# Hybrid encoder layer on eight cores: input tiles from two issuing engines, eight PSUM banks in the up stage, four up units begun together, later score steps

## The chip, the cores and the metric

The kernel runs on the 8 cores of one Trainium2 chip. The time is the device time of one execution in microseconds, that of the slowest core. Cores 0 to 3 lie on one die, cores 4 to 7 on the other. Every core has a TensorE (PE), a VectorE (DVE), a ScalarE (ACT), a GpSimd (POOL) and a SyncE (SP); DMAs are issued by SP and ACT, each with a queue of its own, and run on 16 DMA engines.

## The reference

One layer of a streaming encoder over 1024 prompt rows and 8 groups of 16 sample rows, width 1024:

```
xn  = RMSNorm(x);  p = xn @ w_in       # B, C, x, q k v, z, beta, alpha, gate_a, gate_b
y_a = (B * conv3(C * x)) @ w_a_out
o   = gated delta rule over q, k, v (4 heads of 128), RMSNorm, * silu(z);  y_b = o @ w_b_out
h   = x + (sigmoid(gate_a) * y_a + sigmoid(gate_b) * y_b) @ w_o
f   = square(relu(RMSNorm(h) @ w_up)) @ w_down      # 1024 -> 4096 -> 1024
y   = RMSNorm(h + f)
```

The states of the convolutions and of the delta rule are outputs too.

## The kernel before

Every core owns 128 prompt rows and 16 sample rows (144 columns, as features lie on the partitions), and computes keys and values of all 1024 prompt rows that can come before them. So the eight cores run the same program on different rows and read the same weights. There are no exchanges between cores. All matmuls of the front and of the last stages use a split into a rounded part (`hi`) and a remainder (`lo`): ACT casts the rounded part, DVE or POOL subtracts it, and TensorE multiplies hi by hi, hi by lo and lo by hi.

A list of steps, `STEPS` from `plan()` (L178 to L262), is written out by hand; every engine walks it in the same order and runs the steps that it has a function for. Nothing is reordered at run time: an engine that waits holds up all that stands behind it.

**Front** (up to about 45 us). SP issues x: the first 348 columns of tile 0 (L575), the rest of tile 0 (L576), tiles 1 to 7 (L578), then the second key weights and the table. ACT issues the vectors (L1072), the first 256 columns of the first key weights (L1073, semaphore `kv_first`), the gate weights (L1074, `w8_in`) and the rest of the first key weights (L1075, `kvw_in[0]`). Then ACT, in `front` (L1071 to L1108), casts the first weights, scales tile 0 in two parts and tile 1, casts the rest of the weights (L1097) and the gate weights, and goes on with a tile and a square in turn. DVE forms the remainders (L1392). TensorE warms up with `N_WARM` wide matmuls (L674), and then for each tile k does nine products for the first key unit and six for the gates (L670 to L698); tile 2 needs the rest of the weights.

**Units.** `UNITS` (L78 to L116) lists 28 input and mixer units of 128 or 256 output features, and then 8 units `wo`, 32 units `up` and 8 units `dn` of four parts each; a unit's weights are 512 KB. A unit's result goes to one PSUM bank of 512 columns, `bank_of(job)` (L518), and the wait at L955 holds TensorE until the bank's former user has been read (`released`, L521). `OP_AFTER` (L73) says after how many units the two score steps stand (`op`, L889): a decay matmul, which ACT exponentiates, and a score matmul, which DVE multiplies with it (L1639). The steps take two banks of the rotation, as jobs `decay` and `score`. They stand at the end of the triangular solve, a chain of small DVE instructions, from which a pipeline over nine chunks follows (`e1` to `e8`), with units in between.

**Last stages.** For `wo`, `up` and `dn`, weights come into a ring of 4 slots, loaded by SP as soon as a slot's remainder has been formed. ACT casts them (L1274), and DVE, or POOL for every third unit, subtracts (L1672, L1898), into 6 split buffers, each step `AHEAD` = 5 units ahead of the unit itself. A unit has 16 products: for each of 8 k-tiles, hi by 288 columns (L996) and lo by 144 (L997). `EARLY` (L141) lets the first units of a stage run a part of their k-tiles before the stage's last inputs exist: for `up`, three units begin with k-tiles 0 to 5, and each then does its last two. A tile of `up`'s input is formed from a `wo` unit by DVE (L1739, L1741), ACT (L1338) and DVE again (L1681, `hs_lo`). Every `up` unit is emptied by ACT (L1333, `lo_part`), DVE (L1749, `up_sum`, which releases the bank, and L1753, `hidden_sq`), ACT (L1342) and POOL (L1944, `hid_lo`). `hidden_sq` has three buffers: the fourth waits for POOL. The `dn` unit 0 takes hidden tiles 24 to 31 in its fourth part.

Of the kernel before, what the change touches and what calls it, by code (L numbers as in the profile page):

```python
# [33 lines left out]
KD = D // P  # L34
# [13 lines left out]
TF = FF // P  # L48
# [21 lines left out]
V_END = V_DT + H  # L70


OP_AFTER = (19, 21)  # L73
N_WARM = 4

# [38 lines left out]
UNITS, JOBS = _unit_list()  # L116
# [10 lines left out]
N_FOUR = 16  # L127
# [10 lines left out]

TICK_STEPS = (("e8", 4), ("e4", 3), ("e5", 3), ("e2", 1), ("e6", 3), ("e1", 0), ("e7", 3), ("e3", 2))

EARLY = {"wo": (2, 6), "up": (3, 6)}  # L141

NSPLIT, AHEAD = 6, 5
NA = 5
# [8 lines left out]
KV_CUT = 2 * P  # L153
# [7 lines left out]
N_SET = 10  # L161
LAG_S = dict(TICK_STEPS)["e8"]
MIX_JOB = JOBS.index(("wo", 0))
N_MIX = next(n for n, u in enumerate(UNITS) if u[0] == "wo")


# [98 lines left out]
def build():  # L265
    nc = bass.Bass("TRN2", target_bir_lowering=False)
    dram = lambda name, shape, kind: nc.dram_tensor(name, shape, F32, kind=kind).ap()
    x_t = dram("x_t", (P, KD, NX), "ExternalInput")
    w_kv = dram("w_kv", (KV, P, D), "ExternalInput")
# [52 lines left out]
    low, up = con[:, C_LOW:C_LOW + P], con[:, C_UP:C_UP + P]  # L322
# [27 lines left out]
    x_raw = at("x_raw", r_y, KD, NX)  # L350
# [8 lines left out]
    kvw = at("kv_raw", r_wr, 2, D)  # L359
# [102 lines left out]
    x_in = [sem(f"x_in{k}") for k in range(KD)]  # L462
    con_in, gate_in, res_in, state_in = (sem(n) for n in ("con_in", "gate_in", "res_in", "state_in"))
    kvw_in = [sem("kvw_in0"), sem("kvw_in1")]
    kv_first, w8_in, x_first, warmed = sem("kv_first"), sem("w8_in"), sem("x_first"), sem("warmed")
# [49 lines left out]
    cols = lambda c: slice(c * P, c * P + rows(c))  # L515
    ocols = lambda e: slice(0, P) if e == 0 else slice(P, OWN)

    bank_of = lambda job: job % 2 if N_FOUR <= job < MIX_JOB else job % 4  # L518

    READER = ("ga", "gb", "q", "c", "decay")  # L520
    released, n_act, n_dve = [], 0, 0  # L521
# [39 lines left out]
    with ps_es, nc.Block() as block:  # L561
        @block.sync
        def _(sp):
# [9 lines left out]
                sp.dma_start(kvw[:, f % 2, :], w_kv[f]).then_inc(kvw_in[f % 2], 16)  # L573

            sp.dma_start(x_raw[:, 0, 0:X_CUT], x_t[:, 0, 0:X_CUT]).then_inc(x_first, 16)  # L575
            sp.dma_start(x_raw[:, 0, X_CUT:NX], x_t[:, 0, X_CUT:NX]).then_inc(x_in[0], 16)  # L576
            for k in range(1, KD):
                sp.dma_start(x_raw[:, k, :], x_t[:, k, :]).then_inc(x_in[k], 16)  # L578
            load_kv(1)
            sp.dma_start(con[:, :], table).then_inc(gate_in, 16)  # L580
# [65 lines left out]
        def _(pe):  # L646
# [332 lines left out]
            def split_products(n, kind, i, part, bank, k0, k1):  # L979
                hi, lo = sw_hi[(n - N_MIX) % NSPLIT], sw_lo[(n - N_MIX) % NSPLIT]  # L980
                for k in range(k0, k1):
                    if kind == "wo":
                        x = mixc[:, k, :, :]
                        if i == 0:
                            pe.wait_ge(mix_lo, k // 2 + 1)
                    elif kind == "up":
                        x = hsc[:, k, :, :]
                        if i == 0:
                            pe.wait_ge(hs_lo, k + 1)
                    else:  # L990
                        x = hidc[:, 8 * part + k, :, :]
                        if i == 0:
                            pe.wait_ge(hid_lo, 8 * part + k + 1)
                    w = slice(k * P, (k + 1) * P)
                    first, last = k == 0 and part == 0, k == KD - 1 and (kind != "dn" or part == 3)
                    whole = lambda: mm(ps[:, bank, 0:2 * OWN], hi[:, w], x, start=first, stop=last)  # L996
                    rest = lambda: mm(ps[:, bank, 0:OWN], lo[:, w], x[:, 0, :], start=False, stop=False, skip_group_check=True)  # L997

                    for product in (rest, whole) if last else (whole, rest):
                        done = product()  # L1000
                return done

            def split_unit(n, kind, i, part, bank):

                pe.wait_ge(*lo_at[n])
                hi, lo = sw_hi[(n - N_MIX) % NSPLIT], sw_lo[(n - N_MIX) % NSPLIT]
                if kind in EARLY and i < EARLY[kind][0]:

                    together, early = EARLY[kind]
                    split_products(n, kind, i, part, bank, 0, early)  # L1010
                    if i == together - 1:
                        for m in range(n - i, n + 1):
                            split_products(m, kind, UNITS[m][1], 0, bank_of(UNITS[m][3]), early, KD).then_inc(unit_done, 1)
                else:
                    split_products(n, kind, i, part, bank, 0, KD).then_inc(unit_done, 1)
                if kind == "dn" and i == 0 and part == 0:

                    pe.wait_ge(h_folded, 3)
                    mm(ps[:, 4, 0:OWN], ones, hsq[:, 0, :], start=True, stop=True).then_inc(mlp_ssq, 1)
                if kind == "dn" and part == 3 and i == KD - 1:  # L1020

                    pe.wait_ge(hf_folded, KD - 2)
                    mm(ps[:, 5, 0:1], hfsum[:, 0:P], ones[:, 0:1], start=True, stop=False)
                    mm(ps[0:SLEN, 7, 0:1], hfsum[:, P:OWN], ones[:, 0:1], start=True, stop=False)
# [30 lines left out]
        def _(act):  # L1055
# [14 lines left out]

            def front():  # L1071
                nc.scalar.dma_start(vec[:, :], vectors).then_inc(con_in, 16)  # L1072
                nc.scalar.dma_start(kvw[:, 0, 0:KV_CUT], w_kv[0, :, 0:KV_CUT]).then_inc(kv_first, 16)  # L1073
                nc.scalar.dma_start(w8[:, :, :], w_gate).then_inc(w8_in, 16)  # L1074
                nc.scalar.dma_start(kvw[:, 0, KV_CUT:D], w_kv[0, :, KV_CUT:D]).then_inc(kvw_in[0], 16)  # L1075
                act.wait_ge(set_up, 1)
                nc.scalar.mul(warm[:, :], halfs[:, 0:2], 1.0)

                def square(k):
                    fn(squares[:, k, :], x_raw[:, k, :], ACT.Square).then_inc(sq_done, 1)  # L1080

                def scaled(k, a, b):
                    nc.scalar.mul(x_hi[:, k, a:b], x_raw[:, k, a:b], vec[:, V_G1 + k:V_G1 + k + 1]).then_inc(x_hi_done, 1)

                act.wait_ge(kv_first, 16)
                nc.scalar.copy(kvw_hi[:, 0, 0:KV_CUT], kvw[:, 0, 0:KV_CUT]).then_inc(kvw_hi_done, 1)
                act.wait_ge(con_in, 16)
                act.wait_ge(x_first, 16)
                scaled(0, 0, X_CUT)
                act.wait_ge(x_in[0], 16)  # L1090
                scaled(0, X_CUT, NX)
                for k in range(1, KD):
                    act.wait_ge(x_in[k], 16)
                    scaled(k, 0, NX)
                    if k == 1:
                        act.wait_ge(kvw_in[0], 16)
                        nc.scalar.copy(kvw_hi[:, 0, KV_CUT:D], kvw[:, 0, KV_CUT:D]).then_inc(kvw_hi_done, 1)  # L1097
                        act.wait_ge(w8_in, 16)
                        act.wait_ge(warmed, 1)
                        nc.scalar.copy(w8c[:, :, 0:2 * H], w8[:, :, :]).then_inc(w8_hi, 1)  # L1100
                    elif k < KD - 1:
                        square(k - 2)
                square(KD - 3)
                split_kv(1)
                for k in (KD - 2, KD - 1):
                    square(k)
                for g in range(3):
                    gates_off(g)  # L1108
# [177 lines left out]
            def unit(n):  # L1286
# [36 lines left out]
                elif kind in ("wo", "up") or part == 3:  # L1323

                    m = job - MIX_JOB

# [685 lines left out]
```

## Time and profile before

| what | value |
| --- | --- |
| median of 3 runs | 470.09 us (469.48 to 494.76) |
| profiled execution | 467.43 us |
| its span, slowest core (core 2) | 465.9 us; all cores 459.4 to 465.9 us |
| PE busy | 435.3 us (93%), 3515 matmuls |
| DVE, ACT, POOL busy | 313.1, 223.7, 155.4 us |
| DMA | 72.35 MB, mean 155 GB/s |
| chain that ended last | PE 48%, DVE 20%, issue 9%, DMA 8%, ACT 6%, POOL 5% |

A PE that is busy 93% of the span is near its end only where it is the last to be ready; the chain of waits tells in which stretch that is so. In the chain, TensorE's first key units (L653) stand with 19%, the input units (L976) with 7%, and in the last stages it is the weights' DMA (6%), POOL's `hidden` (4%), DVE's `hidden_sq` (4%) and DVE's `w_lo` (3%). The profiled execution lies 2.66 us below the median of the runs.

### The profile page before, as it was taken

The numbers are of one execution on the slowest core, as the hardware profiler recorded it, in microseconds if no ns is written. First come the engines' busy times: TensorE is split into PE (matmuls) and PEld (weight loads), VectorE is DVE, ScalarE is ACT, GpSimd is POOL, SyncE is SP. The second block draws the span as 40 slices with busy tenths as digits, with TensorE's granted clock in tenths as the row PEclk, the third lists the DMA queues.
The fourth block names the chain that finished last, engine by engine and source line by source line (L and its number), as shares of the span: only waits on it lengthen the run. The fifth ranks groups of instructions, "written<-read, shape, count | busy, mean of one in ns | idle before, by whom it ended". The sixth has DMA issues, their size and how long they took to land.

```text
span 465.9 us, 10611 instructions; the slowest of 8 cores (459.4 to 465.9 us)
## 1 busy us (share of the span) xinstructions
PE 435.3 (93%) x3515; PEld 415.8 (89%) x3515; DVE 313.1 (67%) x593; ACT 223.7 (48%) x518; POOL 155.4 (33%) x193
## 2 busy tenths in 40 slices
PE   5999999999999997999999998998989999989985
PEld 2998999999999996998888878998979999989985
DVE  1794876799867786354553558685887777856762
ACT  3870424477674421433435162365656766554641
POOL 1001010212211568750000001043788776446361
PEclk9898999999999999899999999997999999998998
DMA  7911011110323985343212455676756777767741
GB/s 201 317 63 47 0 46 46 46 46 2 137 82 103 288 268 191 137 152 122 91 48 93 173 195 179 185 260 195 227 192 220 269 254 239 224 212 224 250 137 51
DMA packets 22064, 72.35 MB, mean 155 GB/s; under 512 B 2936, under 2 KB 4476, under 8 KB 22012
## 3 DMA queue, kind: packets, MB, share of 16 engines
q1 hardware_dynamic: 21292, 70.84, 46.2%
q10 hardware_dynamic: 720, 0.85, 0.7%
q8 instruction: 29, 0.48, 0.4%
q14 instruction: 23, 0.19, 0.1%
HBM read 70.51 MB, written 1.17 MB: 154 GB/s over the span
## 4 chain that ended last, share of the span: by engine, by line
PE 48%; DVE 20%; issue 9%; DMA 8%; ACT 6%; POOL 5%; DVEq 1%; ACTq 1%; POOLq 0%; SPq 0%
PE ps L653 19%; PE ps L976 7%; DMA w_ring<-w_units 6%; POOL hidden L1944 4%; DVE hidden_sq L1753 4%; DVE w_lo L1672 3%; DVE inv_part L1563 3%; DVE inv_rows L1565 2%; DMA kv_raw<-w_kv 2%; ACT w_hi L1274 2%; PE ps L874 2%; PE ps L859 2%; PE ps L886 2%; PE ps L996 2%; PE ps L776 2%
## 5 line engine op out<-in xcount | busy, mean ns | idle before, releaser
L1274 ACT CAST w_hi<-w_ring 128x1024 fp32r<-128x1024 f32 x67 | 69.9, 1047 | 16.2 <-DMA w_ring<-w_units 14.6
L1672 DVE TENSOR_TENSOR w_lo<-w_ring,w_hi 128x1024 fp32r<-128x1024 f32 x45 | 62.3, 1389 | 19.8 <-ACT w_hi L1274 19.8
L1898 POOL TENSOR_TENSOR w_lo<-w_ring,w_hi 128x1024 fp32r<-128x1024 f32 x22 | 53.2, 2419 | 66.1 <-ACT w_hi L1274 58.6
L996 PE MATMUL ps<-h_scaled,w_hi 128*128 128x288 f32 x256 | 67.0, 348 | 5.6 <-DVE up_sum L1749 4.0
L976 PE MATMUL ps<-xn,w_ring 128*128 128x144 f32 (+1 forms) x512 | 68.8, 292 | 3.2 <-DVE o_pt L1639 2.8
L996 PE MATMUL ps<-hidden,w_hi 128*128 128x288 f32 x256 | 65.2, 346 | 4.8 <-DVE w_lo L1672 3.1
L976 PEld LDWEIGHTS ps<-xn,w_ring 128*128 128x128 f32 x512 | 65.5, 193 | 4.1 <-issue 3.7
L653 PE MATMUL ps<-x_hi,kv_hi 128*128 128x348 f32 (+1 forms) x192 | 64.2, 334 | 3.8 <-DVE x_lo L1392 3.8
L653 PE MATMUL ps<-x_hi,kv_lo 128*128 128x348 f32 (+1 forms) x192 | 62.9, 328 | 0.0
L653 PE MATMUL ps<-x_lo,kv_hi 128*128 128x348 f32 (+1 forms) x192 | 62.8, 327 | 0.0
L997 PE MATMUL ps<-hidden,w_lo 128*128 128x144 f32 x256 | 58.5, 234 | 0.0
L997 PE MATMUL ps<-h_scaled,w_lo 128*128 128x144 f32 x256 | 56.3, 241 | 0.0
L996 PEld LDWEIGHTS ps<-h_scaled,w_hi 128*128 128x128 f32 x256 | 48.5, 197 | 7.0 <-issue 7.0
L996 PEld LDWEIGHTS ps<-hidden,w_hi 128*128 128x128 f32 x256 | 48.8, 193 | 5.8 <-issue 5.8
L997 PEld LDWEIGHTS ps<-hidden,w_lo 128*128 128x128 f32 x256 | 49.5, 195 | 0.0
L997 PEld LDWEIGHTS ps<-h_scaled,w_lo 128*128 128x128 f32 x256 | 49.1, 199 | 0.0
L653 PEld LDWEIGHTS ps<-x_hi,kv_hi 128*128 128x128 f32 x192 | 37.2, 194 | 5.6 <-issue 5.5
L653 PEld LDWEIGHTS ps<-x_lo,kv_hi 128*128 128x128 f32 x192 | 37.2, 194 | 0.0
L653 PEld LDWEIGHTS ps<-x_hi,kv_lo 128*128 128x128 f32 x192 | 37.1, 193 | 0.0
L1515 DVE SCALAR_TENSOR_TENSOR acc<-pre,vec,acc 128x1043 f32<-128x1043 f32 x24 | 33.3, 1388 | 3.5 <-ACT acc L1144 1.6
L1944 POOL TENSOR_TENSOR hidden<-hidden_sq,hidden 128x144 fp32r<-128x144 f32 x32 | 28.6, 894 | 12.3 <-ACT hidden L1342 12.3
L1903 POOL TENSOR_TENSOR o_f<-o_v,minus_half 128x4 f32<-128x4 f32 (+1 forms) x2 | 2.0, 1002 | 76.9 <-DVE o_v L1654 76.9
(283 smaller groups left out, 798.7 us busy)
## 6 DMA issues: line engine op xcount, KB each, us to landing
w_ring<-w_units SPq DMA_DIRECT2D x107, 512.0 KB, 4.5
x_raw<-x_t SPq DMA_DIRECT2D x7, 520.0 KB, 13.4
kv_raw<-w_kv SPq DMA_DIRECT2D x7, 512.0 KB, 3.4
w_over_a<-w_units SPq DMA_DIRECT2D x4, 512.0 KB, 5.3
kv_raw<-w_units SPq DMA_DIRECT2D x2, 512.0 KB, 4.0
x_res<-x_t SPq DMA_DIRECT2D x1, 576.0 KB, 4.8
w_over_hi<-w_units SPq DMA_DIRECT2D x1, 512.0 KB, 4.3
w_over_lo<-w_units SPq DMA_DIRECT2D x1, 512.0 KB, 5.8
```

The lines of the kernel that those rows point to most:

```text
L653: done = mm(ps[:, bank, 0:b - a], y[:, s, w], x[:, k, a:b], start=(k == 0 and n == 0), stop=(k == KD - 1 and n == 2))
L776: done = mm(ps[0:n, 5 + c % 2, h * P:h * P + n], kv[:, h, cols(c)], kv[:, h, cols(c)], start=True, stop=True)
L976: done = mm(ps[:, bank, 0:wide], w(k), xn[:, k, NOWN - wide:NOWN], start=(k == 0), stop=(k == KD - 1))
L996: whole = lambda: mm(ps[:, bank, 0:2 * OWN], hi[:, w], x, start=first, stop=last)
L997: rest = lambda: mm(ps[:, bank, 0:OWN], lo[:, w], x[:, 0, :], start=False, stop=False, skip_group_check=True)
L1274: nc.scalar.copy(sw_hi[m % NSPLIT][:, :], slot_of(n)).then_inc(hi_act, 1)
L1515: both(acc[:, :], pre[:, f % 2, w:w + wide], cw(H + f, w), acc[:, :], ALU.mult, ALU.add).then_inc(conv_done, 1)
L1563: solve_step(tensor(prod, inv_rows[:, j + 1:QP, j:j + 1].to_broadcast([P, n, j]), inv_rows[:, j:j + 1, 0:j].to_broadcast([P, n, j]), ALU.m ...
L1672: tensor(sw_lo[m][:, :], slot_of(n), sw_hi[m][:, :].bitcast(F32), ALU.subtract).then_inc(lo_dve, 1)
L1753: both(hid[:, i % 3, :], up_s[:, m, :], 0.0, up_s[:, m, :], ALU.max, ALU.mult).then_inc(sq_hid, 1)
L1898: tensor(sw_lo[m][:, :], slot_of(n), sw_hi[m][:, :].bitcast(F32), ALU.subtract).then_inc(lo_pool, 1)
L1944: tensor(hidc[:, f, 1, :], hid[:, f % 3, :], hidc[:, f, 0, :].bitcast(F32), ALU.subtract).then_inc(hid_lo, 1)
```

## The change

Five edits. Tiles 1, 3, 5 and 7 of x are issued by ACT, tiles 2, 4 and 6 by SP; the first part of the first key weights is issued by SP, right behind the first part of tile 0, and tile 1 takes its place on ACT. One warm-up matmul of four is dropped. Both score steps stand one unit later. The `up` units go through eight banks in place of four. Four `up` units, not three, begin together, with five k-tiles, not six, and then take the last three k-tiles in turn, a k-tile for all four before the next. One wait is added, for the bank in which the sum of squares of h is formed (bank 4, which an `up` unit now uses).

```diff
-OP_AFTER = (19, 21)
-N_WARM = 4
+OP_AFTER = (20, 22)
+N_WARM = 3
-EARLY = {"wo": (2, 6), "up": (3, 6)}
+EARLY = {"wo": (2, 6), "up": (4, 5)}
+UP_JOB = JOBS.index(("up", 0))
+UP_BANKS = (0, 1, 2, 4, 5, 6, 7, 3)
-    bank_of = lambda job: job % 2 if N_FOUR <= job < MIX_JOB else job % 4
+    bank_of = lambda job: (job % 2 if N_FOUR <= job < MIX_JOB else
+                           UP_BANKS[(job - UP_JOB) % 8] if UP_JOB <= job < UP_JOB + TF else job % 4)
             sp.dma_start(x_raw[:, 0, 0:X_CUT], x_t[:, 0, 0:X_CUT]).then_inc(x_first, 16)
+            sp.dma_start(kvw[:, 0, 0:KV_CUT], w_kv[0, :, 0:KV_CUT]).then_inc(kv_first, 16)
             sp.dma_start(x_raw[:, 0, X_CUT:NX], x_t[:, 0, X_CUT:NX]).then_inc(x_in[0], 16)
-            for k in range(1, KD):
+            for k in range(2, KD, 2):
                 sp.dma_start(x_raw[:, k, :], x_t[:, k, :]).then_inc(x_in[k], 16)
...
-                        for m in range(n - i, n + 1):
-                            split_products(m, kind, UNITS[m][1], 0, bank_of(UNITS[m][3]), early, KD).then_inc(unit_done, 1)
+                        for k in range(early, KD):
+                            for m in range(n - i, n + 1):
+                                done = split_products(m, kind, UNITS[m][1], 0, bank_of(UNITS[m][3]), k, k + 1)
+                                if k == KD - 1:
+                                    done.then_inc(unit_done, 1)
...
                     pe.wait_ge(h_folded, 3)
+                    pe.wait_ge(*released[max(m for m in range(job_of["dn", 0]) if bank_of(m) == 4)])
...
                 nc.scalar.dma_start(vec[:, :], vectors).then_inc(con_in, 16)
-                nc.scalar.dma_start(kvw[:, 0, 0:KV_CUT], w_kv[0, :, 0:KV_CUT]).then_inc(kv_first, 16)
+                nc.scalar.dma_start(x_raw[:, 1, :], x_t[:, 1, :]).then_inc(x_in[1], 16)
                 nc.scalar.dma_start(w8[:, :, :], w_gate).then_inc(w8_in, 16)
                 nc.scalar.dma_start(kvw[:, 0, KV_CUT:D], w_kv[0, :, KV_CUT:D]).then_inc(kvw_in[0], 16)
+                for k in range(3, KD, 2):
+                    nc.scalar.dma_start(x_raw[:, k, :], x_t[:, k, :]).then_inc(x_in[k], 16)
```

## Rows read from the trace of the kernel before

**Rows 1.** All cores of the profiled execution: span and mean granted clock.

```profile
core 2: 465.9 us, clock 0.974
```

**Rows 2.** What TensorE waited for on core 2: us in total, times, longest us.

```profile
PE ps L996 <- DVE up_sum L1749: 4.0, 7, 1.5
...
PE ps L653 <- DVE x_lo L1392: 3.8, 3, 3.2
...
PE ps L976 <- DVE o_pt L1639: 2.8, 1, 2.8
...
PE ps L996 <- DVE h_scaled L1681: 1.6, 1, 1.6
```

**Rows 3.** Early DMA issues, core 2: queue, number, KB, us to landing.

```profile
x_raw<-x_t SPq DMA_DIRECT2D x1, 520.0 KB, 8.7
...
x_raw<-x_t SPq DMA_DIRECT2D x1, 346.0 KB, 7.1
...
kv_raw<-w_kv ACTq DMA_DIRECT2D x1, 128.0 KB, 7.3
```

**Rows 4.** Windows of core 2: busy by engine, clock, DMA share, GB/s.

```profile
11.00:12.00 1.00, 0.61 (x4) 0.35 (x4) 0.56 (x2) 0.88 (x1) 0.00 (x0) 1.00 1.03 411
...
14.00:15.00 1.00, 1.00 (x5) 1.00 (x4) 0.43 (x1) 1.00 (x3) 0.00 (x0) 0.50 1.00 304
```

**Rows 5.** Front, core 2: timeline (start, duration), then a window as Rows 4.

```profile
1.50 0.42 SPq L576 DMA_DIRECT2D x_raw<-x_t  x1
...
1.97 5.85 SPq L578 DMA_DIRECT2D x_raw<-x_t  x7
...
13.63 0.83 ACT L1097 CAST kv_hi<-kv_raw 128x768 fp32r<-128x768 f32 x1 [1.75 <-DMA kv_raw<-w_kv]
...
17.23 0.40 PE L653 MATMUL ps<-x_hi,kv_hi 128*128 128x348 f32 x1 [0.23 <-DVE x_lo L1392]
...
17.20:36.30 19.10, 19.07 (x120) 19.10 (x121) 16.77 (x14) 14.55 (x17) 0.00 (x0) 1.00 0.39 136
```

**Rows 6.** Timeline around the two score steps, core 2.

```profile
183.87 2.25 PE L976 MATMUL ps<-xn,w_ring 128*128 128x148 f32 x16 [2.81 <-DVE o_pt L1639]
...
186.92 1.33 PE L912 MATMUL ps<-con,q_squares 128*128 128x1 f32 x16
...
188.55 3.42 PE L976 MATMUL ps<-xn,w_ring 128*128 128x148 f32 x16
...
192.87 0.16 DVE L1695 TENSOR_TENSOR u_pre<-ps,c_sb 128x16 f32<-128x16 f32 x1
```

**Rows 7.** Ten microseconds of the front on core 3, columns as in Rows 4.

```profile
10.00:20.00 10.00, 8.73 (x34) 8.09 (x35) 6.51 (x7) 7.83 (x10) 0.00 (x0) 0.66 0.98 326
```

**Rows 8.** Timeline at the start of the up stage, core 2.

```profile
323.06 0.28 ACT L1333 COPY lo_part<-ps 128x144 f32<-128x144 f32 x1 [2.22 <-PE ps L996]
```

**Rows 9.** The same place on core 0.

```profile
321.09 0.37 DVE L1681 SCALAR_TENSOR_TENSOR h_scaled<-h,vec,h_scaled 128x144 fp32r<-128x144 f32 x1 [0.62 <-ACT h_scaled L1338]
...
322.23 0.28 ACT L1333 COPY lo_part<-ps 128x144 f32<-128x144 f32 x1
...
322.33 2.38 POOL L1898 TENSOR_TENSOR w_lo<-w_ring,w_hi 128x1024 fp32r<-128x1024 f32 x1 [6.74 <-ACT w_hi L1274]
...
323.03 1.86 DVE L1753 SCALAR_TENSOR_TENSOR hidden_sq<-up_sum 128x144 f32<-128x144 f32 x1
```

**Rows 10.** Up stage, core 2: ScalarE's longest wait; two GpSimd instructions.

```profile
ACT hidden L1342 <- DVE hidden_sq L1753: 24.3, 31, 2.0
...
356.28 2.39 POOL L1898 TENSOR_TENSOR w_lo<-w_ring,w_hi 128x1024 fp32r<-128x1024 f32 x1 [0.26 <-ACT w_hi L1274]
...
362.70 2.39 POOL L1898 TENSOR_TENSOR w_lo<-w_ring,w_hi 128x1024 fp32r<-128x1024 f32 x1 [0.24 <-ACT w_hi L1274]
```

**Rows 11.** Timeline at the up stage's end, core 2.

```profile
386.55 0.37 PE L996 MATMUL ps<-hidden,w_hi 128*128 128x288 f32 x1 [0.43 <-POOL hidden L1944]
...
393.63 0.49 POOL L1944 TENSOR_TENSOR hidden<-hidden_sq,hidden 128x144 fp32r<-128x144 f32 x1 [0.88 <-ACT hidden L1342]
```

## The prediction

> **What bounds the kernel now.** The forecast is made for core 2, the slowest in the list of cores [rows 1]; with what lies around its span the profiled execution took 467.43 us, 2.66 below the median of 470.09, and I add that difference back at the end. The chain of waits, the second view, runs mostly through TensorE, so I read next what TensorE waited for. Four entries touch the change [rows 2]: 4.0 us for DVE's `up_sum` (a bank in the up stage), 3.8 for `x_lo` (the front), 2.8 for `o_pt` (the score steps), 1.6 for `h_scaled` (begin of the up stage). They add up to 12.2 us, the most that the edits aim at. The third view, the timelines, has to tell whether TensorE is the last to be ready where each of them stands.
>
> **x tiles and first weights (front): +0.3 us, from -0.5 to +1.5.** The two queues share the DMA engines: 128 KB of first weights land 7.3 us after issue, 346 KB of x in 7.1, though both are issued at the same time [rows 3, 5]. So what lands when goes by pairs, one DMA of each queue. Before, the pairs behind the small first one are (first weights, tile 0's second part), (gate weights, tile 1), (rest of the weights, tile 2). After, they are (tile 1, first weights), (gate weights, second part of tile 0), (rest of the weights, tile 2). Down to the end of the third pair the bytes are the same. So the rest of the weights lands when it did, ACT casts it from 13.63 [rows 5], and behind that stand the chopped gate weights, tile 2's `x_hi`, and its `x_lo`, until TensorE begins k-tile 2 at 17.23. From there to 36.3 TensorE works without a stop: 19.07 of 19.10 us, 120 matmuls [rows 5]. Its start I take as unchanged.
>
> What gets worse is in front of it. The first weights now share their turn with 520 KB in place of 346, and the second part of tile 0 comes a place later. Tile 1 was issued at 1.97 and landed 8.7 later, at 10.7; the second part was issued at 1.50 and landed at 8.6 [rows 3, 5]. So the second part can be 2.1 us late. Behind it TensorE has two thirds of k-tile 0, k-tile 1 and the gates of k-tile 0, in all 21 products before 17.23. At 19.07 us for 120 they need 3.4 us at full clock [rows 5], and 6.7 at half, at which TensorE stands here [rows 4]. From 10.7, plus 1.5 for scaling and subtraction (an estimate: two instructions like the 0.83 us cast of 13.63, on a wider tile), that ends between 15.6 and 18.9. The second is 1.7 us past 17.23; as no stretch before was wholly at half clock, I make the bound +1.5. On the other side, a tile that lands earlier on ACT's queue can take away the 0.23 wait and a little more: -0.5. I take +0.3, nearer to the case in which the slack hides it.
>
> The rest of this edit costs nothing. ACT issues three DMAs more, at 0.42 each as SP's [rows 5], while it waits for the first weights; without that cover they cost 1.3. SP is done sooner than after its seven issues of 5.85 us [rows 5], and the second key weights, behind them on SP's queue, are needed only after the 19.1 us. The dropped warm-up matmul lies ahead of a wait of 3.2 us [rows 2].
>
> The queues in parallel do carry more: 411 GB/s in a microsecond with both against 304 with SP's alone [rows 4]. The Trainium skill, page "DMA: Bandwidth & Descriptors", section "Issuing engines are not separate DMA queues", holds that spreading issues over engines only saves issue time; this trace does not agree on the rate. By either the sum stays: what TensorE waits for at 17.23 is the rest of the weights, in the same pair as before.
>
> **Score steps one unit later: -2.6 us, from -3.1 to -2.0.** TensorE idles 2.81 us ahead of the unit at 183.87, because its bank still holds the scores that DVE multiplies [rows 6]. DVE is late for a reason of its own, the transposes that end the triangular solve, and comes no sooner. With the steps a unit later, the unit of 183.87 uses a bank that ACT has read already, and it runs in the gap: 2.25 us of the 2.81. At 183.87 TensorE then starts the next unit, the one that stands at 188.55 now. What is late next is the second score step. Its bank is then that of an `x` unit, which DVE empties: the row of 192.87 ends 1.06 us after that unit's end at 191.97 [rows 6]. Of this some 0.4 pass under the decay matmul, and 0.7 are a new wait. Queued behind it on TensorE are the score matmul, the 16 one-column products (1.33) and the next chunk step. They end near 188.8, where now the unit ends at 191.97: a gain of 3.1 us. A part of it is clock. The same unit of 16 products takes 2.25 us at 183.87 and 3.42 at 188.55, behind the one-column products and the stall [rows 6]. These small products stay, now behind a wait of 0.7, so the unit after them can again be 1.1 slower, which makes the upper bound -2.0. The middle, 2.6, is nearest to a clock that is low half of that time. From there on the units and chunk steps are TensorE's work without a long gap, so what is won here reaches the up stage.
>
> **Four up units together: -0.4 us, from -0.9 to 0.** On core 2 TensorE is 2.22 us late for ACT's `lo_part` at 323.06 [rows 8]. On core 0 ACT's first `lo_part` starts at 322.23 [rows 9], 0.8 behind the last input tile, and that no order of products can shorten much. Behind it the next `hidden_sq` of DVE starts at 323.03 and lasts 1.86, until POOL's `w_lo` of 2.38 us is over [rows 9]. So the 1.6 us stall for `h_scaled` [rows 2] vanishes, but the path regains only part of core 2's own lateness (323.06 against 322.23, half of 0.8); on core 0 nothing. The last k-tiles go in turn over four units, which lets unit 0 end a little later than it could, inside the same bound.
>
> **Eight banks: 0, from -1.5 to +1.2.** Through the up stage ACT waits 24.3 us, 31 times, for `hidden_sq`, and POOL's `w_lo` comes each 6.42 us, once in three units [rows 10]: 2.14 us a unit, 68.5 for 32. Without the 4.0 us of bank waits [rows 2] TensorE needs 64.5 for them, 2.0 a unit. It is ahead anyway, and the bank wait is this lead being taken back. With eight banks it runs further ahead, until it waits for split weights, or for the last hidden tile. Its remainder is ready at 394.12; TensorE's first down products start at 386.55 [rows 11], and three parts of 2.0 and seven eighths of a fourth bring it to tile 31 at about 394.3. There is no slack, so a lead turns into a wait there. The ends are one bank wait, the longest (1.5), kept, and a unit slowed by 1.2 after a pause, as at 188.55 [rows 6]. The added wait for bank 4 asks for a unit that was read long before, price 0; its queue behind is all of `dn`. Without that cover it costs one unit, 2.1.
>
> **Sum:** +0.3 - 2.6 - 0.4 + 0 = -2.7 us. 467.43 - 2.7 = 464.7 in the frame of the profile, and 464.7 + 2.66 = 467.4 as a median.
>
> **Rivals.**
> (1) All the waits go. TensorE's 12.2 us [rows 2] would give 470.09 - 12.2 = 457.9. For it: TensorE is busy 93%. Against it: the period of 6.42 is set by DVE, ACT and POOL, and the start at 17.23 by a DMA. Chance 0.10. The Trainium skill, page "Perfetto Trace Analysis", section "Matmul Optimizations", asks that all eight PSUM banks be used; this trace does not show that the banks set the pace.
> (2) TensorE's lead is kept: the 4.0 us of bank waits alone come off besides, since the split weights lie five units ahead: 467.4 - 4.0 = 463.4. Against it stands the absent slack at tile 31. Chance 0.13.
> (3) Slower: the second part of tile 0, behind tile 1's pair, comes late enough for the pause to pull the clock down in the TensorE-bound 19.1 us. On core 3 the granted clock was 0.66 over ten microseconds of the front [rows 7], thus 6.8 us at half, worth 6.8 x (1 - 2.25/3.42) = 2.3 us by the two units [rows 6]; with the late products (+1.5) the front is 3.8 late. 467.4 - 0.3 + 3.8 = 470.9. It decides from the point where the front loses over 3.0 us, all that the other edits win. For it: 2.1 us of lateness that is plain from the pairs. Against it: 21 products of slack. Chance 0.17.
> (4) The clock behind the score steps stays low, and the gain there is spent in a later wait: the change does not do what it says, 470.0. Chance 0.10, partly within my range.
>
> **Numbers.** The forecast has 0.50. All lower bounds together are -6.0, all upper ones +0.7, thus 464.1 to 470.8. The range for 8 in 10 takes in rivals 2, 3 and 4 and leaves out the first: 462.5 to 471.5. A measurement of this kernel tells some 2% from no change, so faster means under 460.7 and slower above 479.5. Faster is rival 1 with little else, 0.11; slower needs two of the front's losses at once, 0.03; the rest is 0.86.
>
> **What will show it.** In the front: k-tile 2 within 0.5 us of 17.23, L721 near 36.3; rival 3 shows both late and a clock below 1. Around 183: no wait for `o_pt` over 0.7 us, and the unit that began at 188.55 begins at 183.9; the chunk step behind it 2 to 3 us earlier. In the up stage: `w_lo` still every 6.4 us, no wait for `up_sum`, but in its place one for split weights or a hidden tile. The forecast is wrong if the first `lo_part` comes much sooner than 0.8 us after the last input tile, if the period falls, or if the front moves by over 1.5 us.

## The result, and the profile after

The changed kernel takes 472.19 us in the median of 20 executions (469.38 to 476.06), the kernel before 469.5 on the same chip: ratio 1.0071, interval [1.0056, 1.0087]. By the ratio it is 3.3 us slower (by the two medians 2.7) where 2.7 us less were forecast, and its median is 0.7 us outside the range.

The list of cores, the first and the last two of eight (span, mean granted TensorE clock), already says that this is more than late waits:

```profile
core 0: 466.1 us, clock 0.962
...
core 6: 471.4 us, clock 0.961
core 7: 469.8 us, clock 0.969
```

Before, core 2 had 0.974 and was the lowest of eight, up to 0.993 [rows 1]. Now no core is above 0.970, and in all 20 timed executions the mean over the cores lies between 0.952 and 0.966. The windows of core 2 in the stage of the triangular solve show where (length; busy us of PE, PEld, DVE, ACT, POOL with instruction counts; granted clock; DMA share; GB/s):

```profile
146.00:154.00 8.00, 8.00 (x57) 8.00 (x57) 6.10 (x15) 4.66 (x19) 2.40 (x7) 0.83 0.20 70
...
162.00:170.00 8.00, 8.00 (x55) 8.00 (x55) 6.54 (x15) 2.48 (x9) 4.63 (x12) 0.81 0.79 231
170.00:178.00 8.00, 8.00 (x56) 8.00 (x55) 6.23 (x17) 2.61 (x10) 4.76 (x14) 0.81 0.66 217
178.00:186.00 8.00, 8.00 (x52) 7.38 (x51) 4.74 (x9) 1.62 (x6) 7.86 (x4) 0.81 0.81 232
```

A clock of 0.81 lies between the two levels, 1.2 and 2.4 GHz, that the rows of before know (0.50 and 1.00). TensorE is busy all the time and does 52 to 57 products in 8 us; at 1.00 it does 67 (below). The stretches come on all eight cores, between 146 and 200 us and again from 299 to 317, and the kernel before had none in its profile. Nothing that the change edits is issued between 40 and 175 us, apart from what the front pushes back.

What the edits did is seen on core 2 as well. The front (timeline: start, duration, engine, line; in brackets idle time before it and what ended it):

```profile
8.60 0.39 ACT L1096 CAST kv_hi<-kv_raw 128x256 fp32r<-128x256 f32 x1
...
10.73 1.92 ACT L1093 ACTIVATE x_hi<-x_raw,vec 128x692 fp32r<-128x692 f32 x2 [1.25 <-DMA x_raw<-x_t]
...
12.79 0.63 PE L657 MATMUL ps<-x_hi,kv_hi 128*128 128x348 f32 x1 [1.25 <-DVE x_lo L1402]
13.28 0.83 ACT L1107 CAST kv_hi<-kv_raw 128x768 fp32r<-128x768 f32 x1 [0.63 <-DMA kv_raw<-w_kv]
...
17.34 1.16 ACT L1093 ACTIVATE x_hi<-x_raw,vec 128x1040 fp32r<-128x1040 f32 x1 [1.06 <-DMA x_raw<-x_t]
36.78 1.97 PE L725 MATMUL ps<-con,sum_d 128*128 128x1 f32 x18
```

The rest of the weights is cast at 13.28 (13.63 before [rows 5]): as forecast, its landing did not move. The second part of tile 0 is waited for (1.25 us), and so is tile 3 at 17.34. The first weights' cast has no idle time ahead of it any more: ACT was held by its own DMA issues. Its table load stands at 7.20 us, before at 3.01, so seven issues took it 4.2 us longer than four, not the 1.3 that I had worked out. Here that is 0.5 us more than the landing covers: the first weights, issued at 1.51, land 6.6 us later, and their cast starts at 8.60. It costs little, as TensorE waits for the second part of tile 0 next.

The score steps:

```profile
184.65 1.22 PE L901 MATMUL ps<-g_steps,con 128*128 128x512 f32 x2
185.70 1.24 PE L910 MATMUL ps<-q_t,kv 128*128 128x128 f32 x8
186.81 2.47 PE L980 MATMUL ps<-xn,w_ring 128*128 128x148 f32 x16
...
189.58 2.28 PE L980 MATMUL ps<-xn,w_ring 128*128 128x148 f32 x16
...
192.63 0.35 PE L910 MATMUL ps<-q_t,kv 128*16 128x16 f32 x8 [0.47 <-DVE u_pre L1705]
```

The 2.81 us for `o_pt` [rows 6] are gone, the new wait for DVE is 0.47 (0.7 forecast), and the unit that took 3.42 us takes 2.28; it now stands ahead of the 16 one-column products (L916), and before it stood behind them. But all of it begins so late, after some 38 us at 0.81, that the second unit starts at 189.58 where it started at 188.55.

TensorE's waits of the changed kernel, core 2, over the whole run (us in total, times, longest), and POOL's pace in the up stage:

```profile
PE ps L1000 <- POOL w_lo L1908: 6.4, 10, 1.9
PE ps L657 <- DVE x_lo L1402: 4.9, 2, 3.6
PE ps L1000 <- DVE w_lo L1682: 4.8, 6, 1.0
```

```profile
352.06 2.39 POOL L1908 TENSOR_TENSOR w_lo<-w_ring,w_hi 128x1024 fp32r<-128x1024 f32 x1 [0.25 <-ACT w_hi L1284]
358.49 2.39 POOL L1908 TENSOR_TENSOR w_lo<-w_ring,w_hi 128x1024 fp32r<-128x1024 f32 x1 [0.24 <-ACT w_hi L1284]
```

The period is 6.43 us, before it was 6.42 [rows 10]. The bank waits (4.0 us for `up_sum` [rows 2]) are replaced by waits for split weights, as forecast: TensorE runs further ahead and stands there. Of the 11.2 us for `w_lo`, 6.2 lie in the up units, where the kernel before had none, and 5.0 in the down units, where it had 4.3.

### The profile page after: what moved, and what is told of

Read it like the earlier page. It is cut to its first block, busy times and chain, and to the rows that moved or that the text cites. A ratio compares the mean times of both kernels' runs of the same rounds, so it can differ in the third digit from the quotient of the medians.

```text
span 471.4 us, 10608 instructions; the slowest of 8 cores (465.3 to 471.4 us)
## 1 busy us (share of the span) xinstructions
PE 441.4 (94%) x3513; PEld 421.2 (89%) x3513; DVE 313.2 (66%) x593; ACT 223.1 (47%) x518; POOL 154.7 (33%) x193
## 4 chain that ended last, share of the span: by engine, by line
PE 67%; DVE 9%; DMA 8%; POOL 6%; ACT 5%; issue 4%; DVEq 0%; ACTq 0%; POOLq 0%; SPq 0%
PE ps L657 20%; PE ps L980 17%; PE ps L1000 7%; DMA w_ring<-w_units 6%; DVE hidden_sq L1763 4%; POOL hidden L1954 3%; PE ps L974 3%; PE ps L1001 3%; POOL w_lo L1908 3%; ACT w_hi L1284 2%; DMA x_raw<-x_t 2%; PE ps L878 2%; PE ps L863 2%; DVE w_lo L1682 2%; PE ps L890 2%
## 5 line engine op out<-in xcount | busy, mean ns | idle before, releaser
L1682 DVE TENSOR_TENSOR w_lo<-w_ring,w_hi 128x1024 fp32r<-128x1024 f32 x45 | 60.5, 1347 | 20.2 <-ACT w_hi L1284 20.0
L980 PE MATMUL ps<-xn,w_ring 128*128 128x144 f32 (+1 forms) x512 | 73.7, 307 | 0.1
L1000 PE MATMUL ps<-h_scaled,w_hi 128*128 128x288 f32 x256 | 65.0, 338 | 7.4 <-POOL w_lo L1908 4.3
L980 PEld LDWEIGHTS ps<-xn,w_ring 128*128 128x128 f32 x512 | 70.8, 206 | 0.6 <-issue 0.2
L1000 PEld LDWEIGHTS ps<-h_scaled,w_hi 128*128 128x128 f32 x256 | 47.0, 189 | 9.6 <-issue 9.6
L1001 PE MATMUL ps<-h_scaled,w_lo 128*128 128x144 f32 x256 | 55.3, 234 | 0.0
L1001 PEld LDWEIGHTS ps<-h_scaled,w_lo 128*128 128x128 f32 x256 | 47.2, 191 | 0.0
L1763 DVE SCALAR_TENSOR_TENSOR hidden_sq<-up_sum 128x144 f32<-128x144 f32 x32 | 25.1, 784 | 5.7 <-POOL hidden L1954 3.1
```

What stands on the lines that cost most here:

```text
L980: done = mm(ps[:, bank, 0:wide], w(k), xn[:, k, NOWN - wide:NOWN], start=(k == 0), stop=(k == KD - 1))
L1682: tensor(sw_lo[m][:, :], slot_of(n), sw_hi[m][:, :].bitcast(F32), ALU.subtract).then_inc(lo_dve, 1)
L1763: both(hid[:, i % 3, :], up_s[:, m, :], 0.0, up_s[:, m, :], ALU.max, ALU.mult).then_inc(sq_hid, 1)
```

## The experiments

**How the times are read.** Single edits are worth about 1 us of 470, while the ratios of these comparisons have intervals of some 0.4% to each side. Each execution also lists the span and the clock of its cores. So beside the ratio I give the mean span of the cores whose mean clock is above 0.95, less the same of the kernel before that ran beside it; one standard error is 0.3 to 0.4 us. This is the mean core, not the slowest. For stages I use the profiles: the time of an instruction, averaged over the cores with a clock above 0.95.

**One edit each.** The front with three warm-up matmuls; `OP_AFTER = (20, 22)` alone; banks and `EARLY["up"] = (4, 5)` alone; the changed kernel without its front.

```diff
 e1_front      + front's DMA lines of the change, N_WARM = 3
 e2_steps      + OP_AFTER = (20, 22)
 e3_up         + UP_BANKS, wait for bank 4, EARLY["up"] = (4, 5), k-tiles in turn
 e4_no_front   = e2_steps and e3_up
```

> The kernel before with the front edit alone: x tiles issued by two engines, first weights on SP's queue, three warm-up matmuls. Theory F (the front starts the loss): it alone brings the low stretches at a granted clock of 0.81 that the changed kernel shows from 144 us on, in the solve stage, on all cores; the mean granted clock falls from about 0.98 to about 0.96 and the time is 3 to 7 us above the kernel before, 472.5 to 476.5. Theory S (the later score steps start it): the clock stays near 0.98, and the time is within 0 to 1.7 us of the kernel before, 469.5 to 471.2. Theory U (the up stage starts it): as for S.

> The kernel before with the two score steps a unit later and nothing else. Theory F: no stretch at 0.81, mean clock about 0.98, and the gain of the prediction, 2 to 3.1 us: 466.4 to 467.5. Theory S: stretches at 0.81 in the solve stage, mean clock about 0.96 and 2 to 5 us slower, 471.5 to 474.5. Theory U: as for F.

> The kernel before with eight banks and four up units begun together, and nothing else. Theory F: no stretch at 0.81 in the solve stage; the time within 1 us of the kernel before, 468.5 to 470. Theory U: stretches at 0.81, at the begin of the up stage at least, mean clock about 0.965 and 2 to 4 us slower, 471.5 to 473.5. Theory S: as for F.

> The changed kernel with the front as it was (x on SP, first weights on ACT, four warm-up matmuls). Theory F: no stretch at 0.81 at 144 to 200 us, mean clock about 0.98, and 2 to 3.5 us faster than the kernel before: 466 to 467.5. Theories S and U: the low stretches stay, mean clock about 0.965, and the time is 471 to 473.

| kernel | ratio | mean core, us |
| --- | --- | --- |
| e1_front | 0.9988 [0.9945, 1.0032] | +1.0 |
| e2_steps | 0.9982 [0.9936, 1.0027] | -1.2 |
| e3_up | 1.0012 [0.9969, 1.0055] | +1.1 |
| e4_no_front | 0.9984 [0.994, 1.0027] | -0.1 |

None shows the stretches at 0.81 on all cores: in the profile of e3_up two cores have that clock from 162 us on and two more from 284 us on, in that of e2_steps four from 284 us on, in the others none. So on this chip theories F, S and U all fall, as single causes. For the chip of the first comparison that does not decide, as the whole change did not show the stretches again on any later chip either (below). The signs are plain in the mean core: the front and the up stage each cost 1 us, the steps win 1.2, not 2.6, and steps and up stage together come to -0.1, which is their sum (all with an error of 0.3 to 0.4).

**The whole, and the whole less one part.**

```diff
 e5_all        = the changed kernel
 e6_no_up      = the changed kernel, up stage as before
 e7_no_steps   = the changed kernel, OP_AFTER = (19, 21)
 e8_warm4      = the changed kernel, N_WARM = 4
```

> The changed kernel itself once more, with the kernel before beside it. Theory K (the five edits together bring the stretches at 0.81): they are here too, on all cores from about 144 us on, mean clock about 0.962, and 2.5 to 4 us slower than the kernel before. Theory C (the stretches belong to the chip, or to its condition, of the first comparison): none at 144 us in most executions, mean clock 0.975 to 0.985, and by the single edits (front +1.0, up stage +1.1, steps -1.2 us in the mean of the undisturbed cores) 0 to 1.5 us slower than the kernel before.

> Front and score steps, the up stage as it was. Theory K with front and steps as the pair that does it: 0.81 from 144 us on and 2 to 4 us slower than the kernel before. Theory C: no such stretch, and -0.5 to +0.5 us by the single edits.

> Front and up stage changed, the score steps where they were. Theory K with the steps in it: no stretch at 0.81 in the solve stage, and 1 to 3 us slower than the kernel before by the single edits. Theory K with front and up stage as the pair: 0.81 from 144 us on, 4 to 7 us slower. Theory C: no such stretch, 1 to 3 us slower.

> The changed kernel with four warm-up matmuls, as before. If the dropped one is what makes TensorE stand at the low clock at the begin of the front, the low stretch there (6.8 us from 9 us on) is 3.4 us on most cores and the kernel is 1 to 2 us faster than with three; if the late second part of tile 0 makes it, the stretch stays 6.8 us and the times are within 0.5 us. Theory K without the warm-up: 0.81 from 144 us on as in the changed kernel; theory C: none.

| kernel | ratio | mean core, us |
| --- | --- | --- |
| e5_all | 1.0004 [0.9964, 1.0045] | +0.5 |
| e6_no_up | 1.0013 [0.9977, 1.0049] | -0.1 |
| e7_no_steps | 1.0062 [1.0019, 1.0106] | +2.0 |
| e8_warm4 | 1.002 [0.9989, 1.0052] | +0.9 |

The same kernel that was 0.7% slower shows no difference here, and its profile has no stretch at 0.81. Without the steps it is 2.0 us slower, what front and up stage cost singly (1.0 and 1.1). The fourth warm-up matmul changes the low clock at the begin of the front on four of the eight cores (3.4 us at half in place of 6.8 or more), and nothing in the time that can be told from noise.

**The up edit taken apart, and the whole again on another chip.**

```diff
 e9_banks      + UP_BANKS and the wait for bank 4; EARLY["up"] = (3, 6)
 e10_early     + EARLY["up"] = (4, 5) and k-tiles in turn; four banks
 e11_all_again = the changed kernel
```

> The kernel before with eight banks in the up stage and nothing else. In the profiles with the whole up edit the stretch from the last input tile's end to the last hidden_sq is 73.2 to 74.9 us, without it 72.4 to 73.5. Theory B (the banks cost it, as TensorE runs into the down units early and stands there): 73.3 or more, and the time 0.5 to 1 us above the kernel before. Theory E (the four units begun together cost it): 72.4 to 73.2, and the time within 0.3 us.

> The kernel before with four up units begun together on five k-tiles and nothing else. Theory E (the last k-tiles in turn over four units let the first unit end later): the first lo_part 1.5 to 1.75 us behind the last input tile's end in place of 1.04, and the time 0.4 to 1 us above the kernel before. Theory B: 1.0 to 1.3 us and within 0.3 us of the kernel before.

> The changed kernel once more. In the first comparison all its executions had stretches at a granted clock of 0.81 from 144 us on, in e5_all none had. Theory C (the chip or its condition): if this chip shows the stretches in the changed kernel, the kernel before shows them too, with a mean clock under 0.975 in its undisturbed cores, and the ratio is 1.000 to 1.004; if not, both are at 0.98 and the ratio is the same. Theory K (the changed kernel calls them up on some chips alone): the changed kernel at 0.962, the kernel before at 0.985 beside it, ratio 1.006 to 1.009.

| kernel | ratio | mean core, us |
| --- | --- | --- |
| e9_banks | 0.9961 [0.9927, 0.9995] | +0.5 |
| e10_early | 0.9979 [0.9929, 1.0028] | +1.4 |
| e11_all_again | 0.9958 [0.9913, 1.0003] | +0.1 |

With four banks the fourth unit cannot start before the last `wo` unit has left its bank, and the products of all four pile up behind that. On core 4 the last input tile is formed and the first unit emptied so:

```profile
321.26 0.37 DVE L1684 SCALAR_TENSOR_TENSOR h_scaled<-h,vec,h_scaled 128x144 fp32r<-128x144 f32 x1 [0.62 <-ACT h_scaled L1341]
...
324.70 0.28 ACT L1336 COPY lo_part<-ps 128x144 f32<-128x144 f32 x1 [2.40 <-PE ps L996]
```

That is 3.07 us, 4.1 as a mean, against 1.04 before: theory E, and more than it expected. Eight banks alone leave it at 0.8; both together have 1.1 to 1.75 (ten profiles, mean 1.5), without the edit 1.0 to 1.4 (seven, 1.2). From the last input tile to the end of the last `hidden_sq` it is 73.2 to 74.95 us with the whole edit, 72.4 to 73.65 without: means 73.9 and 73.1. It is 72.7 in e9_banks and 74.9 in e10_early, which speaks for E and against B too. So 0.8 us of the up edit's 1.1 are seen inside the stage. They are not the later first unit: the first `hidden_sq` ends 3.45 us behind the last input tile with the edit and 3.43 without, and the fifth is 0.1 us late. The sixth is 0.9 late, the eighth to the nineteenth 0.5, the last 0.8. There TensorE has waits for split weights in place of the bank waits; what makes the lateness I did not isolate. For e9_banks the ratio says 1.8 us faster (0.2 to 3.4) and the mean core 0.5 us slower, and all three ratios of this chip lie below 1; the value of the banks alone stays open.

**Another front, a third chip.** The weights' rest beside tile 1, so that it lands earlier.

```diff
 e12_front2_steps  (e2_steps, and)
   SP:  x0a, x0b, + kv rest, x2, x4, x6      (before: x0a, x0b, x1 ... x7)
   ACT: vec, kv first, + x1, gates, + x3, x5, x7   (- kv rest)
 e13_all_third     = the changed kernel
 e14_steps_again   = e2_steps
```

> The kernel before with the later score steps and another front: first weights stay on ACT's queue beside the second part of tile 0 on SP's, the rest of the weights goes to SP's queue in tile 1's old place, tile 1 to ACT's beside it, then tiles 3, 5, 7 on ACT's and 2, 4, 6 on SP's; four warm-up matmuls. Theory P (landings go by pairs of the two queues, and the rest of the weights is what the front waits for): the rest lands with tile 1, ACT casts it by 12.0 in place of 13.9, TensorE reaches L721 1.0 to 1.9 us earlier than in the kernel before (36.8), and with the steps the kernel is 2 to 3 us faster than before. Theory Q (the bytes ahead do not matter, or TensorE's products of tiles 0 and 1 at the low clock are what it waits for): L721 within 0.5 us of 36.8 and 0.5 to 1.5 us faster than before, from the steps alone.

> The changed kernel on one more chip. Theory C (the stretches at 0.81 on all cores in the first comparison belong to the chip or its condition): either no such stretch here and a ratio of 0.996 to 1.003, or stretches in both kernels. Theory K (the changed kernel calls them up on some chips alone): stretches here, mean clock about 0.962, with the kernel before at 0.985 beside it, and a ratio of 1.006 to 1.009.

> The later score steps alone, beside e12_front2_steps. By e2_steps: mean span of the undisturbed cores 0.8 to 1.5 us under that of the kernel before, ratio 0.995 to 1.0. If the gain of the step edit is the predicted 2.6 us in full, 0.9945 or less.

| kernel | ratio | mean core, us |
| --- | --- | --- |
| e12_front2_steps | 0.9993 [0.995, 1.0035] | -0.4 |
| e13_all_third | 1.0004 [0.9959, 1.0049] | +0.5 |
| e14_steps_again | 1.0002 [0.9969, 1.0035] | -1.1 |

Of e12_front2_steps, core 4:

```profile
12.20 1.16 ACT L1086 ACTIVATE x_hi<-x_raw,vec 128x1040 fp32r<-128x1040 f32 x1 [1.23 <-DMA x_raw<-x_t]
13.27 0.82 ACT L1100 CAST kv_hi<-kv_raw 128x768 fp32r<-128x768 f32 x1
...
38.09 1.97 PE L722 MATMUL ps<-con,sum_d 128*128 128x1 f32 x18
```

Theory P holds for the landing: the cast waits for nothing any more and comes at 12.97 as a mean, 1.0 earlier. It fails for the gain: L721 comes at 37.97 (36.78 before, both means), 1.2 later. So the rest of the weights was only one of the things that come due at 17.2; tile 1 is now 0.7 us later, and TensorE still had the products of the first two tiles before it at the low clock. k-tile 2 is 0.8 late by this. Tile 3, for which ACT waits 1.4 us as a mean and waited nothing before, makes the rest: k-tile 3 is 1.2 late. The steps alone repeat their -1.1.

**The clock in the front.** Eight warm-up matmuls, so that TensorE does not stand idle ahead of its first product; with the whole change and with the steps alone.

```diff
 e15_all_warm8     = the changed kernel, N_WARM = 8
 e16_steps_warm8   = e2_steps, N_WARM = 8
```

> The changed kernel with eight warm-up matmuls in place of three, so that TensorE stands idle for about 1 us and not for 3 to 4 ahead of its first product. Theory L (what the late front costs is the low clock over the products of tiles 0 and 1, which the idle time in front of them brings): the low stretch from 9 us on is gone or 3.4 us in place of 6.8 to 10.2, L721 comes at 36.5 to 37.2 in place of 37.8, and the kernel is 0.5 to 1.2 us faster than the changed one, mean span of its undisturbed cores 462.3 to 463. Theory A (it is the late arrival of the second part of tile 0 and of tile 3 itself, whatever the clock): L721 within 0.3 us of 37.8 and 463.2 to 463.8.

> The kernel before with the later score steps and eight warm-up matmuls; the front's DMAs as before. Theory L: no low stretch in the front, L721 at 36.2 to 36.4 (core 0 of the kernel before, without one, has 36.3) in place of 36.9, and 1.4 to 1.8 us faster than the kernel before in the mean of the undisturbed cores, of which the steps bring 1.15. Theory A: L721 at 36.8 to 37, and 1.1 us faster. If the warm-up matmuls delay the first products, L721 is above 37.2 and nothing is gained.

TensorE on core 4 of the changed kernel (e13_all_third; length, PE busy, clock, DMA share, GB/s), then of e15_all_warm8:

```profile
8.00:12.00 4.00, 1.21 (x3) 0.70 0.98 323
12.00:16.00 4.00, 2.64 (x9) 0.50 1.00 337
```

```profile
8.00:12.00 4.00, 4.00 (x11) 1.00 0.98 328
12.00:16.00 4.00, 3.03 (x17) 1.00 1.03 357
```

The low stretch is gone on all cores, and with the second part of tile 0 at the same place (11.4 us) L721 comes at 37.08 in place of 37.55 to 38.24 (five profiles of the changed kernel, mean 37.8). Theory L: of the 1.0 us that the front is late, 0.7 are the low clock. The other 0.3 appear at k-tile 3 (20.4, before 20.1), while k-tile 2 starts at 17.7 as before. With the DMAs as before there was less to win: 36.8 in e16_steps_warm8, 36.9 in e14_steps_again. But the time does not follow: +0.6 us in the mean core for e15_all_warm8, ratio 1.0018 [0.9982, 1.0054], and +0.1 for e16_steps_warm8, 1.001 [0.9975, 1.0044]. The lead of e15_all_warm8 is lost in the solve stage: its score step comes at 182.2, in the five profiles of the changed kernel at 181.4. There TensorE's units wait for weights, 1.9 us a core against 1.05, and so in e16_steps_warm8, here its core 4:

```profile
159.15 25.91 PE L976 MATMUL ps<-xn,w_ring 128*128 128x144 f32 x192 [3.40 <-DMA w_ring<-w_units]
184.90 1.02 PE L897 MATMUL ps<-g_steps,con 128*128 128x512 f32 x2
```

In that kernel these waits add up to 2.3 us a core, in e14_steps_again to 1.3, and its score step is late by the same 1.0 us (182.2 against 181.2). Both kernels with eight warm-up matmuls ran on one chip, from which no profile of a kernel without them is kept, so it stays open whether these waits come from the warm-up or from the chip.

**Two more comparisons of the whole.**

```diff
 e17_all_fourth, e18_all_fifth = the changed kernel
```

> The changed kernel on one more chip. Theory C (the stretches at 0.81 on all cores in the first comparison belong to the chip or its condition): none here, ratio 0.996 to 1.003, or, where the chip is the one that has them, the kernel before shows them beside it too, with a mean clock of 0.97 or less. Theory K (the changed kernel calls them up on some chips alone): on such a chip 0.962 against 0.985 for the kernel before, ratio 1.006 to 1.009; on the others nothing.

> As for e17_all_fourth, on one more chip. Theory C: no stretch at 0.81 on all cores, ratio 0.996 to 1.003, or such stretches in the kernel before too. Theory K: 0.962 against 0.985 beside it, ratio 1.006 to 1.009.

Ratios 1.0013 [0.9979, 1.0047] and 1.0025 [0.9996, 1.0054], mean core +0.2 and +1.6. Core 2 of e17_all_fourth in the windows of the solve stage:

```profile
146.00:154.00 8.00, 8.00 (x67) 8.00 (x66) 5.80 (x13) 4.86 (x18) 2.36 (x7) 1.00 0.17 50
...
162.00:170.00 8.00, 7.45 (x61) 7.27 (x60) 6.54 (x15) 2.67 (x11) 4.41 (x12) 1.00 0.87 294
170.00:178.00 8.00, 8.00 (x67) 8.00 (x67) 6.33 (x17) 2.76 (x11) 5.04 (x12) 1.00 0.74 251
```

Over the five comparisons (four chips) the changed kernel's mean core is 0.6 us above that of the kernel before, standard error 0.3 by their scatter (0.1 to 1.6); the five ratios average 1.000. Theory K, in the form that the edits by themselves bring the stretches, is refuted: none of the five has them there. Theory C could not be shown either, as no chip had them again. So nearly all of the first comparison's 3.3 us goes beyond what the edits do elsewhere: by the slowest core the five bring nothing, and in the mean core 0.6 us, where the 20 executions of the first comparison have 467.4 and the profile of the kernel before it 463.2. It goes with the 0.81 stretches, in which core 2 spent some 38 us of a stage where TensorE is busy without a gap. What set these off stays open; a chip on which the changed kernel alone trips them is not excluded.

## Why the prediction was wrong

**Front, +0.3 forecast: +1.0** (mean core; on core 2 of the first comparison L725 is 0.45 us late, 36.78 against 36.33). The landings came as worked out: the rest of the weights unchanged, the second part of tile 0 later (mean 9.83 to 11.3, bound 2.1). The term was mis-sized: I took the value "in which the slack hides it" and kept 1.5 as a bound. With the low clock over the 21 products the slack was gone, and eight warm-up matmuls showed that most of it is that clock. Tile 3's later landing (14.6 before, 17.3 after, on core 2) was not priced at all. (The 21 products need 3.3 us at 19.07 us for 120, not 3.4, which changes nothing.) One reading beside the sum was wrong too: that the queues in parallel carry more. From 14 to 20 us, where the changed kernel loads tiles through both queues and the kernel before through SP's alone, the mean over the cores is 303 and 301 GB/s; from 10 to 13 us it is 383 in both. So the rate gave no ground to disagree with the rule that the prediction quotes there, while the landings by pairs did come.

**Score steps, -2.6 forecast: -1.15** (mean of -1.2 and -1.1). The mechanism was right in its waits: none for `o_pt`, a new one for `u_pre`, 0.47 us on most cores (mean 0.7 in e14_steps_again). The low clock did not go, as the middle of the forecast had supposed: it still comes behind the one-column products, on the unit that now stands there, on cores 1, 2, 5 and 6 of e14_steps_again and not on the other four (before on six of eight). Cores 1 and 3:

```profile
192.64 3.50 PE L976 MATMUL ps<-xn,w_ring 128*128 128x144 f32 x16
```

```profile
190.21 2.23 PE L976 MATMUL ps<-xn,w_ring 128*128 128x144 f32 x16
```

The step that failed is the 2.81 us with which I priced the stall. It is core 2's figure, and the slowest core is not the eight. In the trace of before, cores 4 and 7 have this:

```profile
157.52 23.79 PE L976 MATMUL ps<-xn,w_ring 128*128 128x144 f32 x176 [2.57 <-DMA w_ring<-w_units]
```

```profile
156.69 2.20 PE L976 MATMUL ps<-xn,w_ring 128*128 128x144 f32 x16 [1.44 <-DMA w_ring<-w_units]
...
159.75 20.14 PE L976 MATMUL ps<-xn,w_ring 128*128 128x144 f32 x160 [0.86 <-DMA w_ring<-w_units]
...
184.55 2.25 PE L976 MATMUL ps<-xn,w_ring 128*128 128x148 f32 x16 [0.65 <-DVE o_pt L1639]
```

Core 4 waits 2.57 us for weights earlier in the stage and not at all for `o_pt`; core 7 waits 2.30 and 0.65; core 2 waits 0.32 and 2.81. On every core the two add up to 2.6 to 3.25 us: the idle time ahead of `o_pt` is what the weights have left of one slack, until the solve is done. Its mean over the cores is 1.71 us, so with the new wait of 0.5 to 0.7 taken off, a mean gain of 1.0 to 1.2 is what the edit could bring, and a core that waited for weights instead wins nothing.

**Four units together, -0.4, and eight banks, 0: together +1.1** (e3_up). The pace of the loop (6.43 us) and the exchange of one wait for another came as forecast. The gain at the begin did not: the first unit does end later (0.3 us as a mean), which I had put "inside the same bound", and the first `hidden_sq` comes no sooner. That the exchange of waits is free failed as well: 0.8 us are lost in the stage, 0.5 of them by the eighth `hidden_sq`. Why is not known. The bounds of the two terms, -0.9 and -1.5, looked mainly downwards.

**Sum, -2.7: +0.6** over five comparisons, and +1.0 by the single edits. The forecast's direction was carried by the one term taken from one core.

**The rivals.** The slower one had the place right, but 1.0 us, not 3.8, and the front never lost the 3.0 from which it was to decide. That all waits go was wrong for the reason given, and rival 2's lead of 4.0 us turned into waits for split weights. Rival 4 comes nearest: its 470.0 fits the five ratios of 1.000, and the clock behind the score steps does stay low on half of the cores. But the steps alone still bring 1.15 us to the end; it is the front and the up stage that take it back.

**The range.** 472.19 lies outside with stretches at 0.81 that no row of before shows, and no bound of mine held them. Without them, by the five ratios of 1.000, the time would have been about 470, 2.7 us from the forecast and yet inside the range. That would have been luck: the range's width came from the rivals, and not from a doubt about the 2.81 us.

No version beat the kernel before in the slowest core's time by more than the comparisons can tell. The steps alone come nearest: -1.15 us in the mean core, three standard errors in each of two comparisons, with ratios 0.998 and 1.000.

## What to carry to other kernels

An idle gap on the slowest core is not the gap of all cores: before a stall is priced, read the same wait on every core, and ask what the cores without it waited for earlier. Where a stall ends in an event that the waiting engine does not hurry, every earlier wait is taken out of it: here the two made up 2.6 to 3.25 us on each core, and the stall alone 0 to 2.81. With differences of 1 us in 470, the spans of all undisturbed cores settle what the slowest core's time cannot.

## What the runs showed of the hardware

**A third clock.** Besides 0.50 and 1.00 the records have 0.81. In the first comparison it held all eight cores for up to 31 us at a time, in the profile from 146 us on, in the stage in which TensorE runs dense 144-column units. Elsewhere it held pairs of cores, in both kernels (in the kernel before as a mean clock of about 0.925 on two neighbours), as here cores 6 and 7 of e17_all_fourth beside cores 4 and 5, and core 6 in three windows (PE alone):

```profile
core 4: 464.0 us, clock 0.984
core 5: 462.6 us, clock 0.975
core 6: 468.3 us, clock 0.919
core 7: 468.2 us, clock 0.924
```

```profile
280.00:290.00 10.00, 8.69 (x65) 0.88 0.47 160
290.00:360.00 70.00, 70.00 (x498) 0.81 0.66 211
360.00:440.00 80.00, 79.27 (x562) 0.81 0.71 237
```

The Trainium skill, page "TensorE: Matmul & The Clock Gate", section "Seeing it yourself", tells of a peak-current limit that takes a whole die to 13/16 of the clock when three of its cores run dense matmuls. The level agrees with the 0.81 here (13/16 is 0.8125). That it takes a whole die does not agree with this run, where two cores of the die stay at 0.98, and in most executions all cores run the same units at 1.00. Even in the first comparison the pairs of a die part: cores 2 and 3 have one stretch of 30 us from 157 us on, and cores 0 and 1 none longer than 16 us.

**An issuing engine is held back by its own issues.** Three more DMAs of 520 KB moved ACT's table load from 3.01 to 7.20 us, 1.4 us for each, where SP's issues of tiles 1 to 7 took 0.84 (5.85 for seven [rows 5]). An issue is not of one price: on core 2 of the changed kernel ACT's first four take 0.40 to 0.45 us each, the three behind them 1.4, 1.9 and 0.8.
